# The first microseconds of a decoder layer: x, the first weight chunk and the first product in another order

## The chip, the core and the metric

The kernel runs on one core of a Trainium2 chip. The core has a matrix engine (TensorE, PE in the profile; its weight loads are PEld), VectorE (DVE), ScalarE (ACT), GpSimd (POOL) and SyncE (SP), which here only issues transfers. Each engine works through its own queue in order; they wait for each other by semaphores. The metric is the device time of one launch in microseconds, the median of several runs. Times "on the clock" are counted from the start of the profiled span.

## What is computed

One layer for 512 tokens of width 1024, all in float32: RMSNorm, a combined input projection, a recurrent branch and differential attention side by side, an output projection, a mixture of 64 experts, a gate by a second input, and a last RMSNorm. The change concerns the first lines:

```python
hn = RMSNorm(h)                      # h = x, 512 x 1024
z  = hn @ W_in[l]                    # columns = [rec_x 512 | rec_gate 512 | q 512 | k 512 | v 512]
...
q = partial_rope(q.reshape(B, S, H, 2, dh), cos, sin)
k = partial_rope(k.reshape(B, S, H, 2, dh), cos, sin)
...
lam = (jnp.exp(jnp.sum(lq1.astype(f32) * lk1.astype(f32)))
       - jnp.exp(jnp.sum(lq2.astype(f32) * lk2.astype(f32))) + lam_init)
log_a = -RG_C * r.astype(jnp.float32) * jax.nn.softplus(-rg_lambda.astype(jnp.float32))
```

`cos` and `sin` come from the integer positions; `lam` and the softplus of `rg_lambda` are the "small terms" below.

## The kernel before

Tokens lie in NT = 4 tiles of 128. A product in float32 is made of three products in a faster format: each operand is split into a high part (a rounded copy) and a low part (the operand minus the high part), and the terms low x high, high x high and high x low are added up in one bank of PSUM. In the code `ah`/`al` are the high and low parts of the normalised and transposed x, `wh`/`wl` those of the weights, `wraw` the weights as loaded. `split_products` issues the three matmuls for each of eight blocks of 128 rows: 24 matmuls of 128 x 512 for one "unit", which is one token tile times one chunk of 512 columns of W_in. The chunks come in the order q, k, v, rec_x, rec_gate, then two of the output projection; chunk 0 is q, and its four units are called unit 0 to 3. A chunk is loaded, split and used in four quarters (two of the eight row blocks each).

The head of the program goes like this. SP loads the four tiles of x, the four quarters of chunk 0, then the positions and eighteen small transfers, and only then chunk 1. For each tile t, ScalarE sums the squares of a row (`squares`), VectorE makes the mean (`mean_square`), ScalarE the root (`root`), VectorE the reciprocal and the scaled row (`row`, into `rowbuf`), and TensorE transposes it in two halves of four blocks (`row_T_`). ScalarE copies the first half out of PSUM as high part (`row_evac`); VectorE copies the second half and makes both low parts (`x_evac`). The high parts of the weights are made by ScalarE (`split_hi`), the low parts of quarters 1 and 3 by VectorE and of 0 and 2 by GpSimd (both `split_lo`). All transposes of x stand ahead of the first product, and TensorE waits for all four tiles (`row_lo`, `row_evac_v`) before it.

After that VectorE makes the angles of rope (18 short instructions, which wait for the positions) and the small terms (30 short ones, in a chain, with one wait for two exponentials on ScalarE), and only then, for each unit n of q and k, `rope(n)` on the copy that ScalarE made of the unit, and the copy `evac_qk(n)` of its transpose. On TensorE the transpose `qk_T_(n - 1)` stands behind unit n. Units use PSUM banks 0 and 1 in turn, the transposes of q and k banks 2 and 3, those of x banks 0 to 3.

`row_T_` and the semaphores `row_evac_a` and `row_evac_v` also serve a later stage (n = 1: the rows for the router); there the change only renames.

Of the kernel before, what the change touches and what calls it, by code (L numbers as in the profile page):

```python
# [12 lines left out]
ALU = mybir.AluOpType  # L13
ACT = mybir.ActivationFunctionType
AX_X = mybir.AxisListType.X

P = 128
# [56 lines left out]
def build_layer(nc, x, p, positions, ln_mix, w_in, conv_w, conv_b, w_a, b_a, w_i, b_i, rg_lambda,  # L74
# [3 lines left out]
    with ctx:  # L78
# [226 lines left out]
        row_evac_a = sem("row_evac_a")  # L305
        row_evac_v = sem("row_evac_v")
# [125 lines left out]
        HALVES = 2  # L432
        SH_BANK = (5, 6, 7, 6)
# [71 lines left out]
        def _(eng):  # L505
            for t in range(NT):
                eng.dma_start(h[:, t, :], x_v[t]).then_inc(x_in[t], 16)

            def load_chunk(j):
                for q in range(4):  # L510
                    if j:
                        eng.wait_ge((w_lo_g, w_lo_v)[q % 2], 2 * (j - 1) + q // 2 + 1)
# [12 lines left out]
            with nc.allow_non_contiguous_dma(reason="a number for each token"):  # L525
                eng.dma_start(posi[:, :], positions[0].rearrange("(t p) -> p t", p=P)).then_inc(positions_in, 16)
# [125 lines left out]
        def _(eng):  # L652
# [30 lines left out]
            def row_evac(n, t):  # L683

                eng.wait_ge(row_T, HALVES * (NT * n + t) + 1)
                act.activation((hT if n else ah)[:, 0:4, t * P:(t + 1) * P],
                               PS[:, (2 * t) % 4, :].rearrange("p (c n) -> p c n", n=P), ACT.Copy).then_inc(row_evac_a, 1)


            eng.wait_ge(consts, 1)  # L690
            sqrt_table()
            for t in range(NT):
                eng.wait_ge(x_in[t], 16)
                squares(0, t)
                root(0, t)
                if t:
                    row_evac(0, t - 1)
            split_hi(0, 0)
            row_evac(0, NT - 1)
            for q in range(1, 4):  # L700
                split_hi(0, q)
# [3 lines left out]
            eng.wait_ge(lam_v, 3)  # L705
            act.activation(lam[:, 2:4], lam[:, 0:2], ACT.Exp).then_inc(lam_a, 1)
            act.activation(spt[:, 1, :], spt[:, 0, :], ACT.Exp).then_inc(lam_a, 1)
# [295 lines left out]
        def _(eng):  # L1003
# [18 lines left out]
            def split_lo(j):  # L1022
                for q in (1, 3):
# [3 lines left out]
            def x_evac(t):  # L1027

                tile = slice(t * P, (t + 1) * P)
                PSa, PSb = (PS[:, (2 * t + j) % 4, :].rearrange("p (c n) -> p c n", n=P) for j in range(2))  # L1030
                eng.wait_ge(row_T, HALVES * t + 2)
                ch.link(v.tensor_copy(ah[:, 4:8, tile], PSb))
                v.tensor_tensor(al[:, 4:8, tile], PSb, ah[:, 4:8, tile], ALU.subtract).then_inc(row_evac_v, 1)
                eng.wait_ge(row_evac_a, t + 1)
                v.tensor_tensor(al[:, 0:4, tile], PSa, ah[:, 0:4, tile], ALU.subtract).then_inc(row_lo, 1)

            def row_evac(n, t):
                eng.wait_ge(row_T, HALVES * (NT * n + t) + 2)
                v.tensor_copy(hT[:, 4:8, t * P:(t + 1) * P],
                              PS[:, (2 * t + 1) % 4, :].rearrange("p (c n) -> p c n", n=P)).then_inc(row_evac_v, 1)  # L1040


            for t in range(NT):
                mean_square(0, t)
                row(0, t, rowbuf[:, t, :]).then_inc(row_done, 1)
                if t:
                    x_evac(t - 1)
            x_evac(NT - 1)
            split_lo(0)

# [19 lines left out]


            eng.wait_ge(small_in, 16 * 12)
            for j in range(2):
                v.tensor_tensor_reduce(ljunk[:, j, :], lqk[:, 2 * j, :], lqk[:, 2 * j + 1, :], 1.0, 0.0, ALU.mult, ALU.add,
                                       lam[:, j:j + 1]).then_inc(lam_v, 1)
            L = cols[:, RL, :]
            ch.link(v.tensor_scalar(spt[:, 1, :], L, -1.0, None, ALU.mult))
            ch.link(v.tensor_tensor(spt[:, 0, :], L, spt[:, 1, :], ALU.min))
            ch.link(v.tensor_scalar(cols[:, SP8, :], spt[:, 1, :], 0.0, None, ALU.max))
            eng.sem_inc(lam_v, 1)  # L1080
            eng.wait_ge(lam_a, 2)

            ch.link(v.tensor_tensor(lam[:, 0:1], lam[:, 3:4], lam[:, 2:3], ALU.subtract))
            ch.link(v.tensor_scalar(lam[:, 0:1], lam[:, 0:1], LAM_INIT, None, ALU.subtract))

            y0, s0, s2, acc = spt[:, 1, :], spt[:, 0, :], spt[:, 2, :], spt[:, 3, :]
            ch.link(v.tensor_scalar(s0, y0, 2.0, None, ALU.add))
            ch.link(v.reciprocal(s0, s0))
            ch.link(v.tensor_tensor(s0, s0, y0, ALU.mult))
            ch.link(v.tensor_tensor(s2, s0, s0, ALU.mult))  # L1090
            ch.link(v.tensor_scalar(acc, s2, 1.0 / 17, 1.0 / 15, ALU.mult, ALU.add))
            for d in (13, 11, 9, 7, 5, 3, 1):
                ch.link(v.tensor_tensor(acc, acc, s2, ALU.mult))
                ch.link(v.tensor_scalar(acc, acc, 1.0 / d, None, ALU.add))
            ch.link(v.tensor_tensor(acc, acc, s0, ALU.mult))
            ch.link(v.scalar_tensor_tensor(out=cols[:, SP8, :], in0=acc, scalar=2.0, in1=cols[:, SP8, :],
                                           op0=ALU.mult, op1=ALU.add))
            ch.link(v.tensor_scalar(cols[:, SP8, :], cols[:, SP8, :], RG_C, None, ALU.mult))
            ch.link(v.tensor_scalar(gsub[:, :], gsub[:, :], 1.0 - LAM_INIT, None, ALU.mult))

# [483 lines left out]
        def _(eng):  # L1584
# [28 lines left out]
            for j in range(4):  # L1613
                split_lo(j)
# [68 lines left out]
        def _(eng):  # L1683
# [3 lines left out]
            def row_T_(n, t, src):  # L1687

                for j in range(HALVES):
                    b = (2 * t + j) % 4  # L1690
                    if t >= 2:
                        eng.wait_ge((row_evac_a, row_evac_v)[j], NT * n + t - 1)
# [6 lines left out]
            for t in range(NT):  # L1699
                eng.wait_ge(row_done, t + 1)  # L1700
                row_T_(0, t, rowbuf[:, t, :])
            eng.wait_ge(row_evac_v, NT)
            eng.wait_ge(row_lo, NT)

            def split_products(bank, j, pairs, first, last):

                for q in range(4):
                    if first:
                        eng.wait_ge((w_lo_g, w_lo_v)[q % 2], 2 * j + q // 2 + 1)
# [132 lines left out]
            def router(t):  # L1842
                eng.wait_ge(row_evac_a, NT + t + 1)
                eng.wait_ge(row_evac_v, NT + t + 1)
# [272 lines left out]
```

## Time and profile before

| | us |
|---|---|
| median of 3 runs | 1111.62 |
| lowest, highest | 1111.08, 1113.11 |
| the profiled execution | 1116.29 |
| its span | 1114.7 |

| engine | busy us | share of the span |
|---|---|---|
| TensorE | 1025.4 | 92% |
| VectorE | 819.0 | 73% |
| ScalarE | 583.1 | 52% |
| GpSimd | 191.8 | 17% |

The durations below come from the profiled execution, whose own time is 4.67 us above the median of the runs. An engine that is not the last to be ready may idle at no cost, so the shares say little about a change in one stage: the timelines of that stage and the chain of waits through it do.

### The profile page before, as it was taken

To read this page: it belongs to the slowest core of one execution; us is meant where nothing else is said; L and a number is where in the kernel's file an instruction comes from. 1 tells how busy PE (TensorE), PEld (TensorE's weight loads), DVE (VectorE), ACT (ScalarE), POOL (GpSimd) and SP (SyncE) were. 2 spreads that over 40 slices of the span, in tenths; PEclk is the share of its full clock that TensorE was granted. 3 is DMA by queue.
4 is the path that set the end of the run, shared out by engine and by line. 5 is a ranking of instruction groups with operands and counts; after the bars stand their busy time and mean duration, and the time that the engine had idled before them with its cause. 6 is when DMAs were issued, how large, how long until landed. Compare 5 with 4: busy or idle time off the path is not lost.

```text
span 1114.7 us, 14857 instructions
## 1 busy us (share of the span) xinstructions
PE 1025.4 (92%) x4502; PEld 736.4 (66%) x4503; DVE 819.0 (73%) x1364; ACT 583.1 (52%) x812; POOL 191.8 (17%) x173
## 2 busy tenths in 40 slices
PE   4999687689978999999999999999999999988796
PEld 3787456567536677777777776777777777755384
DVE  6644877673678787887788787878877787854896
ACT  4223875512125566556556655655565566544546
POOL 3111210320011122122212211221221122111000
PEclk8999988699998999999999999999999999989798
DMA  7332020323217899999999988998898899976951
GB/s 215 108 100 76 1 76 0 127 119 132 95 35 315 306 354 374 361 360 367 364 350 369 349 353 347 343 358 331 349 353 328 345 370 371 394 314 258 390 192 76
DMA packets 69521, 290.60 MB, mean 261 GB/s; under 512 B 22384, under 2 KB 22896, under 8 KB 43376
## 3 DMA queue, kind: packets, MB, share of 16 engines
q1 hardware_dynamic: 50192, 255.54, 60.2%
q0 software_dynamic: 19008, 33.60, 8.0%
q10 hardware_dynamic: 288, 1.05, 0.3%
q8 instruction: 18, 0.29, 0.1%
q14 instruction: 15, 0.12, 0.0%
HBM read 286.97 MB, written 38.80 MB: 292 GB/s over the span
## 4 chain that ended last, share of the span: by engine, by line
PE 76%; DVE 15%; ACT 5%; issue 3%; DMA 0%; POOL 0%; DVEq 0%; ACTq 0%
PE PS L1978 21%; PE PS L1956 11%; PE PS L1958 11%; PE PS L1957 11%; PE PS L1943 5%; PE PS L1712 3%; PE PS L1713 3%; PE PS L1714 3%; PE PS L1966 2%; DVE wl L1025 2%; DVE h L1513 1%; DVE h L1512 1%; PE PS L1853 1%; PE PS L2046 1%; PE PS L1918 1%
## 5 line engine op out<-in xcount | busy, mean ns | idle before, releaser
L1330 DVE TENSOR_TENSOR ul<-RU,uh 128x2048 fp32r<-128x2048 f32 x132 | 296.6, 2289 | 48.2 <-ACT uh L853 48.2
L853 ACT ACTIVATE uh<-RU 128x2048 fp32r<-128x2048 f32 x132 | 246.2, 1926 | 5.1 <-issue 5.1
L1978 PE MATMUL PS<-WD,WK 128*128 128x512 f32 x528 | 240.2, 598 | 4.3 <-issue 3.9
L1956 PE MATMUL PS<-ul,xgh 128*128 128x512 f32 x528 | 213.5, 404 | 0.0
L1958 PE MATMUL PS<-uh,xgl 128*128 128x512 f32 x528 | 207.5, 393 | 0.0
L1957 PE MATMUL PS<-uh,xgh 128*128 128x512 f32 x528 | 206.4, 391 | 0.0
L1978 PEld LDWEIGHTS PS<-WD,WK 128*128 128x128 f32 x528 | 100.9, 191 | 106.3 <-issue 100.7
L1643 POOL DMA_INDIRECT routed<-WK,ixd x66 | 68.0, 1030 | 525.2 <-DVE WK L1346 496.1
L841 ACT ACTIVATE xgh<-PS 128x512 fp32r<-128x512 f32 x132 | 71.7, 595 | 96.0 <-PE PS L1943 95.9
L1346 DVE TENSOR_SCALAR WK<-PS,wgt 128x512 f32<-128x512 f32 x66 | 49.6, 751 | 93.4 <-PE PS L1978 93.4
L1958 PEld LDWEIGHTS PS<-uh,xgl 128*128 128x128 f32 x528 | 99.7, 189 | 22.2
L1957 PEld LDWEIGHTS PS<-uh,xgh 128*128 128x128 f32 x528 | 100.1, 190 | 19.3
L1956 PEld LDWEIGHTS PS<-ul,xgh 128*128 128x128 f32 x528 | 100.5, 190 | 18.4
L889 ACT ACTIVATE WK<-PS,wgt 128x512 f32<-128x512 f32 x66 | 45.3, 687 | 93.9 <-PE PS L1978 91.3
L1943 PEld LDWEIGHTS PS<-ident,WK 128*128 128x128 f32 x528 | 68.6, 190 | 33.4 <-issue 30.6
L1323 DVE TENSOR_TENSOR xgl<-PS,xgh 128x512 fp32r<-128x512 f32 x132 | 84.4, 681 | 1.2 <-ACT xgh L841 0.9
L1635 POOL DMA_INDIRECT WK<-hf_rows,ixg x66 | 68.2, 1033 | 93.5 <-issue 60.0
L875 ACT ACTIVATE WK<-PS 128x256 f32<-128x256 f32 x66 | 25.3, 383 | 97.0 <-PE PS L1958 97.0
L1943 PE MATMUL PS<-ident,WK 128*128 128x128 f32 x528 | 69.4, 275 | 1.6 <-DVE xtab L1470 0.8
L1712 PE MATMUL PS<-wl,ah 128*128 128x512 f32 x160 | 65.7, 411 | 5.5 <-POOL wl L1611 3.0
L1713 PE MATMUL PS<-wh,ah 128*128 128x512 f32 x160 | 63.7, 398 | 0.0
L1714 PE MATMUL PS<-wh,al 128*128 128x512 f32 x160 | 63.5, 397 | 0.0
(271 smaller groups left out, 1365.0 us busy)
## 6 DMA issues: line engine op xcount, KB each, us to landing
RU<-in_w_dram SPq DMA_DIRECT2D x132, 1024.0 KB, 7.9
WD<-in_w_dram SPq DMA_DIRECT2D x66, 1024.0 KB, 11.9
TL<-routed SPq DMA_DIRECT2D x16, 1024.0 KB, 7.4
wraw<-in_w_in_dram SPq DMA_DIRECT2D x20, 512.0 KB, 4.7
wraw<-in_w_out_dram SPq DMA_DIRECT2D x8, 512.0 KB, 4.6
TL<-in_w_ple_gate_dram SPq DMA_DIRECT2D x2, 2048.0 KB, 11.1
h<-in_x_dram SPq DMA_DIRECT2D x4, 512.0 KB, 6.9
swu<-in_ws_dram SPq DMA_DIRECT2D x2, 1024.0 KB, 5.9
```

The source lines that it names most:

```text
L841: act.activation(xgh[:, s % 2, 4 * j:4 * j + 4, :], PS[:, 2 + j, :].rearrange("p (c n) -> p c n", n=P), ACT.Copy).then_inc(tx_evac, 1)
L853: act.activation(up_half(uh[w][:, :], g), up_half(RU[:, w, :], g), ACT.Copy).then_inc(up_hi, 1)
L1323: v.tensor_tensor(xgl[:, s % 2, 4 * j:4 * j + 4, :], PS[:, 2 + j, :].rearrange("p (c n) -> p c n", n=P), xgh[:, s % 2, 4 * j:4 * j + 4, :] ...
L1330: v.tensor_tensor(up_half(ul[w][:, :], g), up_half(RU[:, w, :], g), up_half(uh[w][:, :], g), ALU.subtract).then_inc(up_lo, 1)
L1712: pe.matmul(PS[:, bank, :], ahi, blo, start=(q == 0 and n == 0), stop=False)
L1713: pe.matmul(PS[:, bank, :], ahi, bhi, start=False, stop=False)
L1714: mm = pe.matmul(PS[:, bank, :], alo, bhi, start=False, stop=end)
L1943: mm = pe.transpose(PS[:, 2 + j, c * P:(c + 1) * P], xg[:, s % 2, :].rearrange("p (q c) -> p c q", c=KC)[:, 4 * j + c, :], ident[:, :])
L1956: pe.matmul(up_bank(s % 2), xh, up_cols(ul[w][:, :], c), start=(c == 0), stop=False)
L1957: pe.matmul(up_bank(s % 2), xh, up_cols(uh[w][:, :], c), start=False, stop=False)
L1958: mm = pe.matmul(up_bank(s % 2), xl, up_cols(uh[w][:, :], c), start=False, stop=(c == KC - 1))
L1978: mm = pe.matmul(PS[:, 6 + n, :], hTe[:, s % 2, c, :], wdn[w][:, c, n * BANK:(n + 1) * BANK], start=(c == 0), stop=(c == FC - 1))
```

## The change

Nothing that is computed changes; instructions of the head are moved between engines and places.

- SP: the positions are loaded first, then tiles 0 and 1 of x, quarters 0 and 1 of chunk 0, tile 2, quarters 2 and 3, tile 3, and then the small transfers as before.
- VectorE: the angles of rope come first. Then rows 0 and 1, the low parts of tile 0, the low parts of weight quarters 0 and 1, row 2, quarters 2 and 3, the low parts of tile 1, row 3. The low parts of tiles 2 and 3 stand ahead of rope(0) and rope(1), and the small terms behind the first `evac_qk`.
- GpSimd no longer splits chunk 0; its first chunk is chunk 1. The counts that others wait for (`low_done`) follow.
- ScalarE: it copies both halves of x out of PSUM (`x_hi`), so VectorE only subtracts (`x_lo_`). Tiles 2 and 3 are copied behind the copies of units 0 and 1, and the two exponentials of the small terms stand behind unit 1.
- TensorE: only tiles 0 and 1 are transposed ahead of the products; tile 2 behind unit 0, tile 3 behind unit 1. Each unit of chunk 0 waits for its own tile. The transposes of x use banks 4 to 7.

TensorE before, the end of the transposes of x (line 1694, the last tile, in two halves) and the first three matmuls of unit 0:

```order
L1694 MATMUL PS<-ident,WK 128x128 [waits row_evac_a,row_done]
L1694 MATMUL PS<-ident,WK 128x128 x3
L1694 MATMUL PS<-ident,WK 128x128 [waits row_evac_v]
L1694 MATMUL PS<-ident,WK 128x128 x3
L1712 MATMUL PS<-wl,ah 128x512 [waits w_lo_g,row_lo,row_evac_v]
L1713 MATMUL PS<-wh,ah 128x512
L1714 MATMUL PS<-wh,al 128x512
```

TensorE now, from the last matmuls of unit 0 to the first of unit 1 (line 1725 transposes x, lines 1744 to 1746 are the three matmuls):

```order
L1744 MATMUL PS<-wl,ah 128x512
L1745 MATMUL PS<-wh,ah 128x512
L1746 MATMUL PS<-wh,al 128x512
L1725 MATMUL PS<-ident,WK 128x128 [waits row_lo,row_done]
L1725 MATMUL PS<-ident,WK 128x128 x3
L1725 MATMUL PS<-ident,WK 128x128 [waits row_lo]
L1725 MATMUL PS<-ident,WK 128x128 x3
L1744 MATMUL PS<-wl,ah 128x512 [waits row_lo]
```

Before, 32 transposes stood ahead of the first product and the product waited for all of x; now the eight of tile 2 stand between units 0 and 1, and a unit waits for the count of its own tile.

VectorE before, from the parts of the last tile of x to the first instruction of the rope angles:

```order
L1032 CAST ah<-PS 128x4x128 [waits row_T]
L1033 TENSOR_TENSOR al<-PS,ah 128x4x128 [waits dve_steps]
L1035 TENSOR_TENSOR al<-PS,ah 128x4x128 [waits row_evac_a]
L1025 TENSOR_TENSOR wl<-wraw,wh 128x1024 [waits w_hi] x2
L1054 CAST posf<-posi 128x4 [waits positions_in]
```

VectorE now, from the low parts of tile 0 to those of tile 1:

```order
L1055 TENSOR_TENSOR al<-PS,ah 128x4x128 [waits row_half0]
L1055 TENSOR_TENSOR al<-PS,ah 128x4x128 [waits row_half1]
L1050 TENSOR_TENSOR wl<-wraw,wh 128x1024 [waits w_hi] x2
L1034 TENSOR_SCALAR rstd<-ssq 128x1 [waits ssq_done]
L1039 RECIPROCAL rstd<-rstd 128x1 [waits root_done]
L1044 SCALAR_TENSOR_TENSOR WK<-h,rstd,gain 128x1024 [waits gain_in,dve_steps]
L1050 TENSOR_TENSOR wl<-wraw,wh 128x1024 [waits w_hi] x2
L1055 TENSOR_TENSOR al<-PS,ah 128x4x128 [waits row_half0]
```

The copy of x (line 1032) is gone from VectorE, the low parts of the weights are four rows instead of two and stand ahead of rows 2 and 3's further steps, and the rope angles are no longer behind them.

The diff, without renamings, the small terms (moved as a block into `small_terms`, unchanged) and the stage of the router:

```diff
+        X_BANK = 4
...
+        def low_done(j, q):
+            if j == 0:
+                return w_lo_v, q + 1
+            in_pool = 2 * (j - 1) + q // 2 + 1
+            return (w_lo_v, in_pool + 4) if q % 2 else (w_lo_g, in_pool)
...
         @block.sync
         def _(eng):
-            for t in range(NT):
+            with nc.allow_non_contiguous_dma(reason="a number for each token"):
+                eng.dma_start(posi[:, :], positions[0].rearrange("(t p) -> p t", p=P)).then_inc(positions_in, 16)
+
+            def load_x(t):
                 eng.dma_start(h[:, t, :], x_v[t]).then_inc(x_in[t], 16)
...
-            load_chunk(0)
+            load_x(0)
+            load_x(1)
+            load_chunk(0, (0, 1))
+            load_x(2)
+            load_chunk(0, (2, 3))
+            load_x(3)
...
+            def x_hi(t):
+                for j, half_done in enumerate((row_half0, row_half1)):
+                    eng.wait_ge(row_T, HALVES * t + j + 1)
+                    act.activation(ah[:, 4 * j:4 * j + 4, t * P:(t + 1) * P],
+                                   PS[:, X_BANK + (2 * t + j) % 4, :].rearrange("p (c n) -> p c n", n=P), ACT.Copy).then_inc(half_done, 1)
...
             eng.wait_ge(consts, 1)
             sqrt_table()
-            for t in range(NT):
...
+            x_norm(0)
+            x_norm(1)
+            x_hi(0)
             split_hi(0, 0)
...
+            split_hi(0, 1)
+            x_norm(2)
+            split_hi(0, 2)
+            split_hi(0, 3)
+            x_hi(1)
+            x_norm(3)
             eng.wait_ge(rope_ready, 1)
...
+                if n < 2:
+                    x_hi(n + 2)
+                if n == 1:
+                    eng.wait_ge(lam_v, 3)
+                    act.activation(lam[:, 2:4], lam[:, 0:2], ACT.Exp).then_inc(lam_a, 1)
+                    act.activation(spt[:, 1, :], spt[:, 0, :], ACT.Exp).then_inc(lam_a, 1)
...
+            def x_lo_(t):
+                for j, half_done in enumerate((row_half0, row_half1)):
+                    eng.wait_ge(half_done, t + 1)
+                    v.tensor_tensor(al[:, 4 * j:4 * j + 4, t * P:(t + 1) * P],
+                                    PS[:, X_BANK + (2 * t + j) % 4, :].rearrange("p (c n) -> p c n", n=P),
+                                    ah[:, 4 * j:4 * j + 4, t * P:(t + 1) * P], ALU.subtract).then_inc(row_lo, 1)
...
+            x_row(0)
+            x_row(1)
+            x_lo_(0)
+            split_lo(0, (0, 1))
+            x_row(2)
+            split_lo(0, (2, 3))
+            x_lo_(1)
+            x_row(3)
...
+                if n < 2:
+                    x_lo_(n + 2)
                 if n < 2 * NT:
                     rope(n)
                 if n:
                     evac_qk(n - 1)
+                if n == 1:
+                    small_terms()
...
-            for j in range(4):
+            for j in range(1, 4):
                 split_lo(j)
...
-            for t in range(NT):
+            def x_T(t):
                 eng.wait_ge(row_done, t + 1)
                 row_T_(0, t, rowbuf[:, t, :])
-            eng.wait_ge(row_evac_v, NT)
-            eng.wait_ge(row_lo, NT)
+
+            x_T(0)
+            x_T(1)
...
+                if j == 0:
+                    eng.wait_ge(row_lo, HALVES * (t + 1))
...
+                if n < 2:
+                    x_T(n + 2)
```

## Rows read from the trace of the kernel before

**Rows 1.** Windows, all engines: stretch, length, busy (count) by engine, clock, DMA, GB/s.

```profile
16.60:23.00 6.40, 1.97 (x8) 1.59 (x9) 5.89 (x11) 4.60 (x7) 2.77 (x2) 0.50 0.46 30
23.00:26.90 3.90, 3.70 (x8) 2.50 (x9) 3.90 (x2) 1.75 (x2) 1.96 (x1) 0.51 0.73 175
36.26:38.32 2.06, 0.41 (x5) 0.42 (x5) 1.82 (x12) 0.60 (x1) 0.00 (x0) 1.00 0.00 0
360.00:980.00 620.00, 619.04 (x2784) 443.00 (x2783) 491.57 (x722) 361.88 (x420) 125.82 (x122) 1.00 0.92 355
```

**Rows 2.** Chain that ended last, in order of time: start, us, what.

```profile
7.84 1.30 DVE WK L1019
...
22.90 4.28 DVE wl L1025 x2
...
37.91 0.66 PE PS L1732 x4
```

**Rows 3.** Timeline of TensorE: start, us, instruction, [idle before it <- releaser].

```profile
15.14 1.16 PE L1694 MATMUL PS<-ident,WK 128*128 128x128 f32 x8 [2.17 <-DVE WK L1019]
18.88 1.97 PE L1694 MATMUL PS<-ident,WK 128*128 128x128 f32 x8 [2.58 <-DVE WK L1019]
23.00 0.77 PE L1712 MATMUL PS<-wl,ah 128*128 128x512 f32 x1 [2.15 <-DVE al L1035]
...
25.27 0.63 PE L1714 MATMUL PS<-wh,al 128*128 128x512 f32 x1
...
30.65 0.39 PE L1712 MATMUL PS<-wl,ah 128*128 128x512 f32 x1
...
35.87 0.39 PE L1714 MATMUL PS<-wh,al 128*128 128x512 f32 x1
...
38.32 0.48 PE L1712 MATMUL PS<-wl,ah 128*128 128x512 f32 x1
```

**Rows 4.** SP's issues of x and positions, transfers by landing, queue q1 from 17 to 20.

```profile
5.13 0.67 SPq L526 DMA_DIRECT2D posi<-in_positions_dram  x1
L507 SPq DMA_DIRECT2D h<-in_x_dram x4: 398/420/739, 0.8 to 2.2; - x4
DMA to landing us min/median/max: 5.2/6.9/8.1
posi<-in_positions_dram SPq DMA_DIRECT2D x1, 2.0 KB, 11.2
cols<-in_conv_b_dram SPq DMA_DIRECT2D x1, 2.0 KB, 5.9
cols<-in_b_a_dram SPq DMA_DIRECT2D x1, 2.0 KB, 2.4
q1 hardware_dynamic: 2655, 0.01, 47.3%
```

**Rows 5.** Timeline of VectorE: rope tables, first and last row; rope(0), first row.

```profile
27.10 0.16 DVE L1054 CAST posf<-posi 128x4 f32<-128x4 int32 x1
...
29.70 0.20 DVE L1069 TENSOR_SCALAR ang<-ang 128x64 f32<-128x64 f32 x1
...
36.82 0.22 DVE L1111 TENSOR_TENSOR MX<-MX,cs 128x64 f32<-128x64 f32 x1
```

**Rows 6.** Timelines of VectorE and ScalarE on the first tiles of x.

```profile
7.22 0.15 DVE L1009 TENSOR_SCALAR rstd<-ssq 128x1 f32<-128x1 f32 x1 [7.10 <-ACT WK L663]
...
10.40 0.60 ACT L686 ACTIVATE ah<-PS 128x512 fp32r<-128x512 f32 x1 [0.98 <-PE PS L1694]
...
11.26 0.69 DVE L1032 CAST ah<-PS 128x512 fp32r<-128x512 f32 x1 [0.31 <-PE PS L1694]
...
17.69 1.05 ACT L681 ACTIVATE wh<-wraw 128x1024 fp32r<-128x1024 f32 x1
```

**Rows 7.** Line 1025 (VectorE, min/median/max of two) and GpSimd's split beside it.

```profile
L1025 DVE TENSOR_TENSOR wl<-wraw,wh x2: 1212/2218/3224, 22.8 to 26.0; 128x1024 fp32r<-128x1024 f32 x2
22.60 2.37 POOL L1611 TENSOR_TENSOR wl<-wraw,wh 128x1024 fp32r<-128x1024 f32 x1 [1.42 <-ACT wh L681]
```

More of the change, by code:

```diff
@@ L505, in _, with load_chunk @@
         def _(eng):
-            for t in range(NT):
+            with nc.allow_non_contiguous_dma(reason="a number for each token"):
+                eng.dma_start(posi[:, :], positions[0].rearrange("(t p) -> p t", p=P)).then_inc(positions_in, 16)
+            def load_x(t):
                 eng.dma_start(h[:, t, :], x_v[t]).then_inc(x_in[t], 16)
-            def load_chunk(j):
-                for q in range(4):
+            def load_chunk(j, quarters=range(4)):
+                for q in quarters:
                     if j:
-                        eng.wait_ge((w_lo_g, w_lo_v)[q % 2], 2 * (j - 1) + q // 2 + 1)
+                        eng.wait_ge(*low_done(j - 1, q))
                     dst = wraw[:, q, :].rearrange("p (c n) -> p c n", n=BANK) if j < 5 else wraw[:, q, :]
                     eng.dma_start(dst, quarter(j, q)).then_inc(raw_in[q], 16)
-            load_chunk(0)
+            load_x(0)
[4 more added lines that the diff above has]
+            load_x(3)
             def small(dst, src):
@@ L523, in rows @@
                 eng.dma_start(dst, src.to_broadcast([P, src.shape[1]])).then_inc(small_in, 16)
-            with nc.allow_non_contiguous_dma(reason="a number for each token"):
-                eng.dma_start(posi[:, :], positions[0].rearrange("(t p) -> p t", p=P)).then_inc(positions_in, 16)
             for j, v in enumerate((lq1, lk1, lq2, lk2)):
@@ L685, in row_evac, with x_norm @@
                 eng.wait_ge(row_T, HALVES * (NT * n + t) + 1)
[L686 to L691, printed above, removed]
-            for t in range(NT):
+                act.activation(hT[:, 0:4, t * P:(t + 1) * P],
+                               PS[:, (2 * t) % 4, :].rearrange("p (c n) -> p c n", n=P), ACT.Copy).then_inc(row_half0, 1)
+            def x_hi(t):
[3 more added lines that the diff above has]
+                                   PS[:, X_BANK + (2 * t + j) % 4, :].rearrange("p (c n) -> p c n", n=P), ACT.Copy).then_inc(half_done, 1)
+            def x_norm(t):
                 eng.wait_ge(x_in[t], 16)
@@ L1020, in row, with split_lo, x_row @@
                                               in1=gain_f if n == 3 else gain[:, :], op0=ALU.mult, op1=ALU.mult)
-            def split_lo(j):
-                for q in (1, 3):
+            def split_lo(j, quarters=(1, 3)):
+                for q in quarters:
                     eng.wait_ge(w_hi, 4 * j + q + 1)
                     v.tensor_tensor(wl[:, q, :], wraw[:, q, :], wh[:, q, :], ALU.subtract).then_inc(w_lo_v, 1)
[L1027 to L1035, printed above, removed]
+            def x_lo_(t):
[4 more added lines that the diff above has]
+                                    ah[:, 4 * j:4 * j + 4, t * P:(t + 1) * P], ALU.subtract).then_inc(row_lo, 1)
+            def x_row(t):
+                mean_square(0, t)
+                row(0, t, rowbuf[:, t, :]).then_inc(row_done, 1)
             def row_evac(n, t):
@@ L1087, in _ @@
[L1087 to L1094, printed above, removed]
@@ new lines, in _, with small_terms @@
+            x_row(2)
+            split_lo(0, (2, 3))
+            x_lo_(1)
+            x_row(3)
+            def small_terms():
+                eng.wait_ge(small_in, 16 * 12)
+                for j in range(2):
+                    v.tensor_tensor_reduce(ljunk[:, j, :], lqk[:, 2 * j, :], lqk[:, 2 * j + 1, :], 1.0, 0.0, ALU.mult, ALU.add,
+                                           lam[:, j:j + 1]).then_inc(lam_v, 1)
+                L = cols[:, RL, :]
+                ch.link(v.tensor_scalar(spt[:, 1, :], L, -1.0, None, ALU.mult))
+                ch.link(v.tensor_tensor(spt[:, 0, :], L, spt[:, 1, :], ALU.min))
+                ch.link(v.tensor_scalar(cols[:, SP8, :], spt[:, 1, :], 0.0, None, ALU.max))
+                eng.sem_inc(lam_v, 1)
+                eng.wait_ge(lam_a, 2)
+                ch.link(v.tensor_tensor(lam[:, 0:1], lam[:, 3:4], lam[:, 2:3], ALU.subtract))
+                ch.link(v.tensor_scalar(lam[:, 0:1], lam[:, 0:1], LAM_INIT, None, ALU.subtract))
+                y0, s0, s2, acc = spt[:, 1, :], spt[:, 0, :], spt[:, 2, :], spt[:, 3, :]
+                ch.link(v.tensor_scalar(s0, y0, 2.0, None, ALU.add))
+                ch.link(v.reciprocal(s0, s0))
+                ch.link(v.tensor_tensor(s0, s0, y0, ALU.mult))
+                ch.link(v.tensor_tensor(s2, s0, s0, ALU.mult))
+                ch.link(v.tensor_scalar(acc, s2, 1.0 / 17, 1.0 / 15, ALU.mult, ALU.add))
+                for d in (13, 11, 9, 7, 5, 3, 1):
+                    ch.link(v.tensor_tensor(acc, acc, s2, ALU.mult))
+                    ch.link(v.tensor_scalar(acc, acc, 1.0 / d, None, ALU.add))
+                ch.link(v.tensor_tensor(acc, acc, s0, ALU.mult))
+                ch.link(v.scalar_tensor_tensor(out=cols[:, SP8, :], in0=acc, scalar=2.0, in1=cols[:, SP8, :],
+                                               op0=ALU.mult, op1=ALU.add))
+                ch.link(v.tensor_scalar(cols[:, SP8, :], cols[:, SP8, :], RG_C, None, ALU.mult))
+                ch.link(v.tensor_scalar(gsub[:, :], gsub[:, :], 1.0 - LAM_INIT, None, ALU.mult))
@@ L1689, in row_T_ @@
                 for j in range(HALVES):
-                    b = (2 * t + j) % 4
-                    if t >= 2:
-                        eng.wait_ge((row_evac_a, row_evac_v)[j], NT * n + t - 1)
+                    b = (2 * t + j) % 4 + (0 if n else X_BANK)
+                    if t >= 2 and n == 0:
+                        eng.wait_ge(row_lo, HALVES * (t - 2) + j + 1)
+                    elif t >= 2:
+                        eng.wait_ge((row_half0, row_half1)[j], NT * n + t - 1)
                     for c in range(4):
```

47 lines of the change are left out of this document (8 added, 39 removed).

## Prediction

> **What bounds the kernel now.** I read the windows by stage first. Over more than half of the span, from 360 to 980 us, TensorE is busy 619 of 620 us [rows 1]. Such a stretch takes as long whenever TensorE enters it: an earlier entry moves the end by as much, unless a later stage takes it back. So the question is when the first product (24 matmuls for each of four token tiles, "units" 0 to 3 of the q columns) runs without a hole. The chain of waits shows which engine decides that [rows 2]: it passes from the rows of x (7.84) through the low parts of the weights (22.90) and the small work after them, nearly all on VectorE, and enters TensorE only with the first transpose of q at 37.91. The timeline of TensorE shows the two holes that this leaves [rows 3]: the first product starts at 23.00, and between the end of unit 1 (35.87 + 0.39 = 36.26) and that transpose it waits 1.65 us. I measure the change by one number: when unit 2's first product starts, 38.32 before.
>
> **The start of x: d later.** In SP's queue the positions now go first. Their issue took 0.67 us [rows 4], so tile 0 of x, issued at 0.79 and landed 5.2 us later (5.99), is issued 0.67 later. The positions are 512 numbers of 4 bytes; where small transfers ran alone, 2655 packets took 47.3% of the DMA time in 3 us [rows 4], so 512 packets cost 512/2655 x 0.473 x 3 = 0.27 us of all engines. Top: 0.67 + 0.27 = 0.94 us. Bottom: 0, since the gain row from ScalarE's queue fills the engines meanwhile and then no longer competes with x. I take d = 0.5, the middle, as no row has this pair. The Trainium skill (DMA: Bandwidth & Descriptors, Rules for kernel authors) says that a transfer with a strided last dimension is cut into one descriptor per element, which speaks against putting this one ahead of x; the packet count agrees. The rope tables, 2.8 us of VectorE from 27.10 to 29.90 [rows 5], now run before x arrives, and cost nothing if the positions land by 7.22 (the first mean on VectorE [rows 6]) - 2.8 = 4.4 us; a small transfer with nothing large ahead landed in 2.4 us [rows 4], here 3.2 on the clock.
>
> The order of the large transfers costs nothing: tile 0 of x landed at 5.99 and tile 3 at 2.2 + 8.1 = 10.3, 1.4 us apart [rows 4]. At that pace the quarters of w now land at about 9.0, 10.3, 13.3 and 14.7 and tiles 2 and 3 at 11.9 and 16.1 (plus d), each over a microsecond ahead of its reader below.
>
> **The first product: 8.3 us sooner.** Times without d. Up to the first transpose nothing changes. ScalarE reads the first half at 10.40 as before, and now the second too, at 11.26, where VectorE's copy started [rows 6]. A step of this size takes 0.60 and the next one overlaps its end by some 0.1, so the high part of weight quarter 0 runs 11.76 to 12.81 (1.05 [rows 6]), quarter 1 to 13.8. VectorE does the two low parts of x until 12.6 (0.69 each, as the copy [rows 6]) and starts the low part of quarter 0 at 12.9.
>
> How long is that? The two rows of this chunk took 3.22 and 1.21 us on VectorE [rows 7]. The first began at 22.82, while GpSimd worked on its own quarter from 22.60 to 24.97, and ended 1.07 after that; the second ran alone. With all four quarters on VectorE, GpSimd has nothing to do here, so I take 1.21; the mean of the two, 2.22, is a rival. Quarter 0 is ready at 14.1, the first product starts at 14.2 + d = 14.7, against 23.00. Quarter 1 follows at 15.3. Then tile 2: its squares 13.7 to 14.9 (1.2 from landing to mean at 5.99 and 7.22), the mean on VectorE when quarter 1 is done, the root at 15.4, the row 15.8 to 17.1 (1.30 [rows 2]). ScalarE meanwhile makes the high quarters 2 and 3 (to 16.5 and 17.5), VectorE the low ones to 18.2 and 19.4, the low parts of tile 1 to 20.6, row 3 to 22.4.
>
> **Unit 0: 7.3 us.** The granted clock was 0.50 before 23.00 and still 0.51 up to 26.9 [rows 1]; from 30.65 to 35.87 the products stand (35.87 - 30.65)/23 = 0.227 us apart [rows 3]. It rose 3.9 us after the first product of a burst with small holes. At 1.2 GHz the products are (25.27 - 23.00)/5 = 0.45 apart [rows 3]. Again 3.9 us low holds some 9 products, and 15 x 0.227 = 3.4 us follow. Quarter 2 is then asked for at 18.8 (ready 18.2) and quarter 3 at 20.1 (ready 19.4), so the burst has no hole. Bounds: at full clock throughout, the low parts set the pace (quarter 3 at 19.4 + 6 x 0.227, 0.7 less); at low clock throughout it is 24 x 0.45 = 10.8, 3.5 more.
> [...]
>
> **What comes between the products: 2.3 us.** The eight transposes of tile 2 now stand behind unit 0 and those of tile 3 behind unit 1: 1.16 us each in the faster row, 1.97 in the slower one at clock 0.50 [rows 1, 3]. They lay in the wait before 23.00; now they lie on TensorE's path. I take 1.16 twice; low clock for the first adds 0.8 at most. Their rows (17.1 and 22.4) are long ready.
>
> **The hole at 36.26: 1.65 us gone.** It was there because rope(0), at 36.82, stood behind the small terms on VectorE, which followed the tables at 29.90: 6.9 us [rows 5]. Now rope(0) needs the sine table (ScalarE, after root 3: 22.5), the copy of unit 0 and tile 2's low parts, together about 26 + d, while its transpose is due at 29.8. The small terms stand behind the first copy of q and finish near 39.7; rope(2), for unit 2, then ends at 40.7, before unit 3 ends (42.0). ScalarE's copy of unit 2 queues behind its wait for the small terms (near 34), 2 us before it is due. Next late would be VectorE's first low part of chunk 1, which can start 0.4 us later after unit 3's reads than before; a GpSimd quarter held it until then anyway, as in the 3.22 row, so 0, at most 0.4. The loads of chunk 1 leave SP behind the same small transfers as before and are first read while unit 3 runs, over ten us later: 0.
>
> **Sum.** Unit 2's first product: 14.7 + 7.3 + 1.16 + 24 x 0.227 + 1.16 + 0.41 (the q transpose) = 30.2, against 38.32: 8.1 us sooner. On the profiled execution's own 1116.29 us (span 1114.7) that is 1108.2; it was 4.67 slower than the median of the runs, so on 1111.62 it is 1103.5, 0.73% less.
>
> **Rivals.**
> (1) The low parts take 2.2 us on VectorE whoever else works. Then quarter 1 is ready at 17.2, row 2 at 19.1, quarter 3 at 23.3 + d; TensorE does the last six products from 23.9 (1.4 at full clock, 2.7 at half), and unit 2 starts between 33.5 and 34.8: 4.2 us gained, 1107.4. Against it: the one row without GpSimd. 8%.
> (2) The positions hold up the head. conv_b, 512 small packets too, took 5.9 us to land [rows 4]. If tile 0 of x lands only 5.2 after that, d is 5.9, and 8.6 - 5.9 = 2.7 is left: 1108.9. At the positions' own 11.2 us [rows 4], the rope tables end at 14.8, VectorE is 7.6 late, and 1.0 is left: 1110.6. For it: rows of 4-byte packets. Against it: conv_b stood behind a larger transfer of that kind, the positions behind all of x and the first weights. 6%.
> (3) Slower: TensorE stays at 1.2 GHz. If the clock rises neither in unit 0 nor in unit 1, the price is 3.5 + 24 x 0.223 = 5.4 + 2 x 0.81 + 0.4 for the q transpose = 10.9 against the 8.1 gained: 1114.4. It is slower by over 0.2% from the end of tile 3's transposes on (10.5). For it: from 16.6 to 23.0, with 1.97 us of work in it, the clock stayed at 0.50 [rows 1]. Against it: the rise after 3.9 us. 3%.
> (4) A later stage takes back most of it, by a wait that I don't see: 5%, between 1106 and 1114. That the change doesn't do what it says is excluded by TensorE's new order, where products stand between the transposes.
>
> **How the numbers follow.** The forecast has 78%. Its own bounds: d from 0 to 0.94 (-0.5, +0.4), unit 0 from -0.7 to +3.5, the first transposes +0.8, and some 0.3 between medians of runs: 1102.0 to 1108.2. This holds the forecast nearly whole and half of (1), 8 in 10 together. The 0.2% (2.2 us) is about what a measurement of this kernel can tell from no change. Faster by more: the forecast, (1) and two thirds of (2), 90%; within: the rest of (2), a part of (3) and (4), 6%; slower by more: 4%.
>
> **What would show it.** First product near 14.7; low parts of chunk 0 at 1.2 us each on VectorE with GpSimd idle; no hole between the four quarters of unit 0; the transposes of tiles 2 and 3 between units 0 and 2; the first transpose of q without a wait; unit 2 at 30.2. The prediction is wrong if tile 0 of x starts its squares later than 7 us, if a low part takes over 2 us, or if unit 2 is 8 us earlier and the end is not.

## The result, and the profile after

| | before | changed |
|---|---|---|
| median, us (22 runs each) | 1111.59 | 1108.49 |
| lowest, highest | 1106.33, 1116.28 | 1105.71, 1111.89 |
| the profiled execution, its span | 1116.29, 1114.7 | 1107.59, 1106.0 |

The ratio is 0.9972, 95% interval 0.9961 to 0.9984: 0.28% faster, 3.1 us where 8.1 were forecast. The sign was right, the size not. "Head" below means the program up to the transposes of q behind unit 4; "end" means the time of the whole launch. Line numbers have moved. In the changed kernel 1725 transposes x, 1744 to 1746 are the three matmuls, 1764 transposes q, 1050 and 1640 make low parts of weights on VectorE and GpSimd, 1136 to 1141 are the six instructions of `rope`.

TensorE's timeline of the changed kernel (columns as in [rows 3], to which it answers):

```profile
10.24 3.58 PE L1725 MATMUL PS<-ident,WK 128*128 128x128 f32 x16 [10.24 <-DVE WK L1044]
15.16 0.47 PE L1744 MATMUL PS<-wl,ah 128*128 128x512 f32 x1 [1.34 <-DVE wl L1050]
...
19.16 0.50 PE L1744 MATMUL PS<-wl,ah 128*128 128x512 f32 x1 [1.01 <-DVE wl L1050]
...
22.03 1.04 PE L1725 MATMUL PS<-ident,WK 128*128 128x128 f32 x8
22.82 0.48 PE L1744 MATMUL PS<-wl,ah 128*128 128x512 f32 x1
...
28.39 1.04 PE L1725 MATMUL PS<-ident,WK 128*128 128x128 f32 x8
29.26 0.60 PE L1764 MATMUL PS<-ident,MX 128*128 128x128 f32 x4
29.62 0.47 PE L1744 MATMUL PS<-wl,ah 128*128 128x512 f32 x1
...
35.19 0.60 PE L1764 MATMUL PS<-ident,MX 128*128 128x128 f32 x4
...
40.87 0.39 PE L1746 MATMUL PS<-wh,al 128*128 128x512 f32 x1
43.78 0.69 PE L1764 MATMUL PS<-ident,MX 128*128 128x128 f32 x4 [2.52 <-DVE MX L1141]
44.20 0.71 PE L1744 MATMUL PS<-wl,ah 128*128 128x512 f32 x1
...
45.12 0.63 PE L1746 MATMUL PS<-wh,al 128*128 128x512 f32 x1
45.55 0.63 PE L1744 MATMUL PS<-wl,ah 128*128 128x512 f32 x1
...
51.37 0.60 PE L1764 MATMUL PS<-ident,MX 128*128 128x128 f32 x4
```

Up to 29.62 the head goes in outline as forecast, but for a hole of 1.01 us in unit 0: transposes of tiles 2 and 3 between the units, the first transpose of q without a wait, unit 2 at 29.62 instead of 38.32, 8.7 us sooner. Then, at 41.26 (40.87 + 0.39), TensorE stops for 2.52 us. The transpose of q behind unit 3 waits for the last instruction of rope(2). After the stop the products of unit 4 stand 0.43 apart (45.12 to 45.55) instead of 0.227.

Windows of the changed kernel (columns as in [rows 1], to which they answer):

```profile
15.16:22.03 6.87, 5.86 (x25) 4.52 (x26) 6.26 (x11) 5.17 (x11) 0.00 (x0) 1.00 0.54 40
36.26:38.32 2.06, 2.06 (x11) 1.70 (x10) 1.68 (x12) 1.04 (x1) 0.00 (x0) 1.00 0.00 0
41.10:43.78 2.68, 0.16 (x1) 0.00 (x0) 2.65 (x5) 1.54 (x2) 2.38 (x1) 1.00 0.62 190
43.78:47.50 3.72, 3.72 (x12) 3.07 (x13) 3.69 (x10) 0.00 (x0) 0.00 (x0) 0.57 0.24 55
```

The stretch in which TensorE had been nearly idle in the old head (36.26 to 38.32, busy 0.41) is full now. The new hole is the third row: TensorE 0.16 us busy, VectorE busy for 2.65 and GpSimd for 2.38 of the 2.68. In the fourth, behind it, the granted clock is 0.57.

What VectorE and GpSimd do there, from the timeline of all engines:

```profile
38.42 2.40 POOL L1640 TENSOR_TENSOR wl<-wraw,wh 128x1024 fp32r<-128x1024 f32 x1 [33.88 <-ACT wh L694]
38.52 0.15 DVE L1125 TENSOR_SCALAR gsub<-gsub 128x1 f32<-128x1 f32 x1
...
38.71 2.19 DVE L1136 TENSOR_TENSOR MX<-MX,cs 128x64 f32<-128x64 f32 x1
...
40.83 0.21 DVE L1137 TENSOR_TENSOR MX<-MX,cs 128x64 f32<-128x64 f32 x1
...
41.09 0.21 DVE L1139 TENSOR_TENSOR MX<-MX,cs 128x64 f32<-128x64 f32 x1
41.14 2.38 POOL L1640 TENSOR_TENSOR wl<-wraw,wh 128x1024 fp32r<-128x1024 f32 x1 [0.32 <-ACT wh L694]
41.34 2.25 DVE L1140 TENSOR_TENSOR MX<-MX 128x64 f32<-128x64 f32 x1
...
43.52 0.21 DVE L1141 TENSOR_TENSOR MX<-MX 128x64 f32<-128x64 f32 x1
```

GpSimd makes the low parts of chunk 1's quarters 0 and 2, starting at 38.42 and 41.14. The small terms end at 38.67 (38.52 + 0.15), so rope(2) begins just then. Its first instruction takes 2.19 us where the same one took 0.22 in rope(0) [rows 5], and ends at 40.90, 0.08 after GpSimd's quarter (40.82). The next three, begun between the two quarters, take 0.21 each. L1140, begun 0.20 after GpSimd's second quarter, takes 2.25 and ends at 43.59, 0.07 after that quarter (43.52). An instruction with a single tensor as input (L1125, of 128 x 1) ran in 0.15 beside the first quarter. The chain of waits of the changed kernel (columns as in [rows 2]) goes through these two:

```profile
38.71 2.19 DVE MX L1136
41.34 2.25 DVE MX L1140
43.78 0.69 PE PS L1764 x4
```

The price: from 35.19 to 43.78 the transposes of q stand 8.59 us apart, and 7.59 from there to 51.37, against 5.93 between 29.26 and 35.19. That is 2.66 + 1.66 = 4.3 us, the second part from the low clock. Before, the same transpose behind unit 4 stood here:

```profile
55.79 0.60 PE L1732 MATMUL PS<-ident,MX 128*128 128x128 f32 x4
```

So the head is only 55.79 - 51.37 = 4.4 us sooner there.

### The profile page after: what moved, and what is told of

It reads as the page before. It is cut to its first block, busy times and chain, and to the rows that moved or that the text cites. A ratio compares the mean times of both kernels' runs of the same rounds, so it can differ in the third digit from the quotient of the medians.

```text
span 1106.0 us, 14859 instructions
## 1 busy us (share of the span) xinstructions
PE 1023.1 (93%) x4502; PEld 736.4 (67%) x4503; DVE 818.2 (74%) x1362; ACT 585.1 (53%) x816; POOL 186.4 (17%) x171
## 4 chain that ended last, share of the span: by engine, by line
PE 79%; DVE 12%; ACT 5%; issue 3%; POOL 1%; DMA 0%; DVEq 0%; ACTq 0%
PE PS L2014 21%; PE PS L1992 11%; PE PS L1994 11%; PE PS L1993 11%; PE PS L1979 5%; PE PS L1744 3%; PE PS L1745 3%; PE PS L1746 3%; PE PS L2002 2%; DVE wl L1050 1%; PE PS L2113 1%; PE PS L2114 1%; PE PS L2115 1%; PE PS L1889 1%; PE PS L1954 1%
```

## The experiments

Theory A: GpSimd's quarters of chunk 1 hold the two-operand instructions of rope(2), and this, with the clock's fall, takes back about 4 us. A2: the small terms alone, with rope(2) behind them, are too late, whoever else works. B: the head of the one profiled execution was luck; in another, unit 0 runs at the low clock and unit 2 starts near 33. C: what is missing is lost in a later stage. "Transposes of q" below are L1764's groups of four, behind units 1, 2, 3, 4; the expectations call the last of these groups "unit 5's", as unit 5 follows it.

**The changed kernel again**, no edit.

> The changed kernel once more, for a second profile of it. Theory A (collision): rope(2) on VectorE is held up by GpSimd's low parts of chunk 1, so the transposes of q tile 2 wait some 2.5 us again (they start near 43.8 instead of 41.1), whatever the clock does; unit 5's transposes come near 51.4, 4.4 us sooner than before, and the ratio stays near 0.997. Theory B (unit 0 was lucky): in another execution TensorE is at 1.2 GHz in unit 0, unit 2 starts near 33 instead of 29.6. Theory C (a later stage): unit 5's transposes come 4.4 us sooner and the rest differs by the granted clock alone.

Measured: 1108.33 us, ratio 0.9968 (0.9950 to 0.9986). Its timelines of VectorE, GpSimd and TensorE:

```profile
38.20 2.40 POOL L1640 TENSOR_TENSOR wl<-wraw,wh 128x1024 fp32r<-128x1024 f32 x1 [33.65 <-ACT wh L694]
38.50 2.19 DVE L1136 TENSOR_TENSOR MX<-MX,cs 128x64 f32<-128x64 f32 x1
...
41.13 2.26 DVE L1140 TENSOR_TENSOR MX<-MX 128x64 f32<-128x64 f32 x1
...
43.58 1.11 PE L1764 MATMUL PS<-ident,MX 128*128 128x128 f32 x4 [2.54 <-DVE MX L1141]
```

The two held instructions, GpSimd's quarter and the wait repeat to 0.02 us, and unit 0 starts at 14.93 at full pace again: the wait was no accident, and B falls for this head. C is taken up at the end of the next section.

**Small terms later**, with both exponentials, behind unit 4.

```diff
-                if n == 1:
+                if n == 4:
                     eng.wait_ge(lam_v, 3)
...
-                if n == 1:
+                if n == 4:
                     small_terms()
```

> The change, with the small terms behind unit 4 instead of unit 1 on VectorE, and the two exponentials on ScalarE likewise. Theory A: rope(2) then runs near 36, before GpSimd's first low part of chunk 1 (38.4); the transposes of q tile 2 start at 41.1 without a wait, unit 4 at 41.5 and at full clock, unit 5's transposes near 47.0 (51.4 in the change); 4 us below the change, near 1104, ratio near 0.993. Theories B and C: as the change, 1108, ratio 0.997.

Measured: 1102.78 us, ratio 0.9910 (0.9876 to 0.9945). Its timelines of VectorE, GpSimd and TensorE:

```profile
35.87 0.23 DVE L1136 TENSOR_TENSOR MX<-MX,cs 128x64 f32<-128x64 f32 x1 [3.49 <-ACT MX L740]
...
38.27 2.40 POOL L1640 TENSOR_TENSOR wl<-wraw,wh 128x1024 fp32r<-128x1024 f32 x1 [33.74 <-ACT wh L694]
39.58 2.17 DVE L1050 TENSOR_TENSOR wl<-wraw,wh 128x1024 fp32r<-128x1024 f32 x1 [2.08 <-ACT wh L694]
...
40.96 0.60 PE L1764 MATMUL PS<-ident,MX 128*128 128x128 f32 x4
```

Rope(2) is done before GpSimd starts, and the transposes of q stand at 29.11, 35.04, 40.96 and 46.92 without a wait: 8.9 us sooner than before at the last. GpSimd now meets VectorE's own quarter (2.17 us, and 2.78 for the next), but rope(3) still ends 0.9 us ahead of its reader. So the place of the small terms is at least a part of the cause; A and A2 both fit.

**Chunk 1's low parts all on VectorE**, the small terms where the change put them.

```diff
-            if j == 0:
-                return w_lo_v, q + 1
-            in_pool = 2 * (j - 1) + q // 2 + 1
-            return (w_lo_v, in_pool + 4) if q % 2 else (w_lo_g, in_pool)
+            if j <= 1:
+                return w_lo_v, 4 * j + q + 1
+            in_pool = 2 * (j - 2) + q // 2 + 1
+            return (w_lo_v, in_pool + 8) if q % 2 else (w_lo_g, in_pool)
...
-                    split_lo(n // NT + 1)
+                    split_lo(n // NT + 1, range(4) if n == NT - 1 else (1, 3))
...
-            for j in range(1, 4):
+            for j in range(2, 4):
                 split_lo(j)
```

> The change, with all four low parts of chunk 1 on VectorE and none on GpSimd; the small terms stay where the change put them. Theory A (GpSimd's quarters hold up rope(2)): rope(2) starts at 38.7 as in the change but takes 1.05 us, ends at 39.8, the transposes at 41.1 don't wait, unit 4 near 41.6; the same 4 us below the change, ratio near 0.993. Rival A2 (VectorE's queue alone is too long, since the small terms stand before rope(2)): the wait at 41.1 stays or grows, as VectorE gets 2.3 us more work; ratio 0.997 or above.

Measured: 1104.09 us, ratio 0.9930 (0.9909 to 0.9951). Its timelines of VectorE and TensorE:

```profile
38.41 0.23 DVE L1136 TENSOR_TENSOR MX<-MX,cs 128x64 f32<-128x64 f32 x1
...
39.07 0.23 DVE L1140 TENSOR_TENSOR MX<-MX 128x64 f32<-128x64 f32 x1
...
39.95 4.62 DVE L1050 TENSOR_TENSOR wl<-wraw,wh 128x1024 fp32r<-128x1024 f32 x4
...
40.81 0.60 PE L1764 MATMUL PS<-ident,MX 128*128 128x128 f32 x4
```

Rope(2) starts 0.3 us before it did in the change, as the whole head does here, and still behind the small terms; but with GpSimd idle it takes 1.03 us (38.41 to 39.22 + 0.22), and the transposes behind unit 3 don't wait. A2 falls, A is shown: neither the late place nor GpSimd's quarters do harm alone, only both at once.

**The kernel before again**, one execution.

> The kernel before once more, for a second profile of it. If the head is not a matter of luck, unit 2 starts at 38.3 and unit 5's transposes near 55.8 again, as the small terms on VectorE set them; what differs between its two profiles lies after 100 us, in the stretches where the granted clock is 0.50 (86 us in the first profile), by some 4 us, as the first was 4.7 us above the median.

Measured: 1112.56 us, span 1111.0. The transposes of q stand at 37.94, 43.91, 49.82 and 55.81, within 0.03 us of the first profile, while the span is 3.7 us shorter. So the head repeats to hundredths, and the spans of single profiles scatter by as much as the gain: sizes are read here from the head and from medians.

**The kernel before, with only its small terms behind unit 4** (the block and the two exponentials moved).

> The kernel before with one part of the change alone, in the place that e2 showed to be free: the small terms (and the two exponentials) behind unit 4. Reading of the hole at 36.26 as the price of the small terms: rope(0) ends near 32.4, the transposes of q tile 0 start at 36.3 without a wait, unit 2 at 36.7 instead of 38.3, no collision with GpSimd (its first low part of chunk 1 starts near 45.5, rope(2) near 43.2): 1.65 us less, 1110, ratio 0.9985. Rival (the hole is set by something else, such as unit 0's copy or the sine table): unit 2 stays at 38.3.

Measured: 1112.01 us, ratio 0.9983 (0.9961 to 1.0004). The first transpose of q stands at 36.12 without a wait (before: 37.91 after 1.65), the one behind unit 4 at 53.94, 1.9 us sooner. The hole at 36.26 was the small terms' doing, as the prediction said; alone its removal can't be told from no change in the time. The line of the first transpose:

```profile
36.12 0.60 PE L1736 MATMUL PS<-ident,MX 128*128 128x128 f32 x4
```

**Quarters 0 and 2 of chunk 0 back on GpSimd**, on top of the small terms later.

The counts in `low_done` follow and are left out here.

```diff
...
-            split_lo(0, (0, 1))
+            split_lo(0, (1,))
             x_row(2)
-            split_lo(0, (2, 3))
+            split_lo(0, (3,))
...
-            for j in range(1, 4):
+            for j in range(4):
                 split_lo(j)
```

> e2 with quarters 0 and 2 of chunk 0 back on GpSimd. If a GpSimd quarter (2.4 us) holds up VectorE's next low part: the first product starts near 16.1 instead of 15.0, quarter 3's part ends near 22.3 instead of 20.1, unit 2 starts 1.9 us later than in e2 (near 31.4), time 2 us above e2. Rival (two engines share the work, so it is faster): unit 2 at 29.5 or sooner.

Measured: 1106.73 us, ratio 0.9938 (0.9919 to 0.9957). Its timelines of VectorE, GpSimd and TensorE:

```profile
13.67 2.35 POOL L1637 TENSOR_TENSOR wl<-wraw,wh 128x1024 fp32r<-128x1024 f32 x1 [9.14 <-ACT wh L691]
14.57 2.53 DVE L1047 TENSOR_TENSOR wl<-wraw,wh 128x1024 fp32r<-128x1024 f32 x1 [1.20 <-ACT wh L691]
...
16.16 0.47 PE L1741 MATMUL PS<-wl,ah 128*128 128x512 f32 x1 [2.40 <-POOL wl L1637]
```

VectorE's quarter, begun beside GpSimd's, ends 1.08 after it (17.10 against 16.02), as in [rows 7]; alone it takes 1.2. The first transpose of q stands at 31.30 instead of 29.11: 2.2 us of the head is what the change gains by keeping GpSimd off chunk 0. In the time the intervals of the kernels with and without it overlap.

**The positions on ScalarE's queue behind the gain row**, on top of the small terms later.

```diff
-            with nc.allow_non_contiguous_dma(reason="a number for each token"):
-                eng.dma_start(posi[:, :], positions[0].rearrange("(t p) -> p t", p=P)).then_inc(positions_in, 16)
...
             load_gain(ln_mix)
+            with nc.allow_non_contiguous_dma(reason="a number for each token"):
+                eng.dma_start(posi[:, :], positions[0].rearrange("(t p) -> p t", p=P)).then_inc(positions_in, 16)
```

> e2 with the positions issued on ScalarE's queue behind the gain row, so that x is first on SP's queue again. If the positions' place ahead of x is what made tile 0 later: its squares start near 6.0 to 6.3 instead of 7.0, the rope tables no longer end after them, the first product starts near 14.2 and unit 2 near 28.7 instead of 29.5; 0.8 us below e2, which the times can hardly tell, the profile can. Rival (the positions cost the same in any queue): squares at 7.0.

Measured: 1109.25 us, ratio 0.9975 (0.9952 to 0.9999). The transfers' view and VectorE's timeline:

```profile
posi<-in_positions_dram ACTq DMA_DIRECT2D x1, 2.0 KB, 8.8
```

```profile
10.08 0.17 DVE L1070 CAST posf<-posi 128x4 f32<-128x4 int32 x1 [9.96 <-DMA posi<-in_positions_dram]
...
13.40 1.28 DVE L1043 SCALAR_TENSOR_TENSOR WK<-h,rstd,gain 128x1024 f32<-128x1024 f32 x1
```

The squares of tile 0 start at 6.18 instead of 6.68, so x did gain what the positions had cost it. But the positions land 8.8 us after their issue, the angles hold VectorE until 12.88, and row 0 starts at 13.40; the first transpose of q stands at 33.87, 4.8 us later than with the positions first. My expectation missed. This is the mechanism of the second rival, the positions holding up the head, in another queue.

**Small terms later, once more**, since its first measurement had six runs.

> The change with the small terms and the two exponentials behind unit 4, the same kernel as in the earlier run of it, since that had few runs and a wide interval. Theory A (GpSimd's quarters of chunk 1 held VectorE's rope): the q transposes stand without a wait near 29.1, 35.0, 41.0 and 46.9, and the ratio to the kernel before lies between 0.990 and 0.994. Rival (the low time was scatter): the same head, but a ratio near the change's own 0.997.

Measured: 1105.35 us against 1112.0, ratio 0.9935 (0.9909 to 0.9960). The transposes of q stand at 29.13, 35.06, 40.98, 46.97. Its TensorE timeline shows another start:

```profile
14.88 0.76 PE L1744 MATMUL PS<-wl,ah 128*128 128x512 f32 x1 [1.23 <-DVE wl L1050]
...
15.87 0.63 PE L1746 MATMUL PS<-wh,al 128*128 128x512 f32 x1
16.30 0.63 PE L1744 MATMUL PS<-wl,ah 128*128 128x512 f32 x1
```

Here unit 0 began with products 0.43 apart and had no hole before quarter 2; the other run began at 0.23 apart and waited 1.03 us there. Both reach the first transpose of q within 0.02 us: slow products and the hole cover each other.

**Both cures together.**

> Both cures together: small terms behind unit 4, and the low parts of chunk 1 all on VectorE. Theory A (both cure the one collision of rope(2) with GpSimd): nothing adds up; the q transposes stand as with either cure alone (29.1, 35.0, 41.0, 46.9, no wait), and the time is within 2 us of the small terms alone. Rival (two losses, of which each cure took one): 2 to 4 us faster than the small terms alone.

Measured: 1104.80 us, ratio 0.9909 (0.9873 to 0.9945). The transposes of q stand at 29.81, 35.74, 41.66 and 47.57, without waits; the first is 0.7 later than expected, since unit 0 ran longer at the slow pace. With either cure the wait is gone, so the head leaves the second nothing to gain, as A has it. The time doesn't decide: the median is 0.6 us below the small terms alone, but the ratios lie 2.9 us apart (0.9909 and 0.9935), which the rival would allow, and their intervals overlap.

What the head gains and what the end gains, side by side. The head's gain is 55.79 less the time of the transpose of q behind unit 4; the end's is (1 - ratio) times the median of before in the same set of runs:

| kernel | head, us | end, us (95%) |
|---|---|---|
| the change | 4.4 | 3.1 (1.8 to 4.3) |
| the change again | 4.7 | 3.6 (1.6 to 5.6) |
| small terms later | 8.9 | 10.0 (6.1 to 13.8) |
| the same again | 8.8 | 7.2 (4.4 to 10.1) |
| chunk 1 on VectorE | 8.9 | 7.8 (5.4 to 10.1) |
| both cures | 8.2 | 10.1 (6.1 to 14.1) |
| GpSimd on chunk 0 | 6.7 | 6.9 (4.8 to 9.0) |
| positions on ScalarE's queue | 4.1 | 2.8 (0.1 to 5.3) |
| before, small terms later | 1.9 | 1.9 (-0.4 to 4.3) |

Within the intervals the end follows the head; only the change's own first row misses, by 0.1 us. The four runs with a head gain above 8 us have intervals that end at or below 0.9960, where the change's begins at 0.9961, so these kernels beat the one before, and the change as first measured. The change's second interval is wider, begins at 0.9950 and overlaps two of the four. The smallest edit, the small terms behind unit 4, is the one to keep.

## Why the prediction was right and wrong

**What bounds the kernel: right within the intervals.** An earlier head moves the end by about as much, as the table shows; what the profiles add to that stands under what stays open. The measure was chosen too early, though: unit 2's start (38.32 to 29.62) was 8.7 us sooner, and the loss came two units behind it. That unit 2 is 8 us earlier and the end is not is the last of the signs of being wrong that the prediction names.

**d: right in kind, in this profile at its top.** The first mean came at 8.19 instead of 7.22 [rows 6]: 0.97, where I had 0.5 with 0.94 as the bound. The six other profiles with the positions first on SP's queue start the squares of tile 0 at 6.57 to 6.69 instead of this one's 7.00, and with the positions moved away they start at 6.18, near the 6.04 of before. So some 0.5 us is the positions' price and the rest is one run's. Tile 0 is issued at 1.30 instead of 0.79, which is the same 0.5. The positions landed near 5.5 on the clock (the first angle began at 5.48), not at 3.2, later than the 4.4 that I had asked for. The last angle began at 8.08 and the squares ended at 8.16 (7.97 + 0.19), so the angles were covered only because x came late too: with the small terms later the squares ended at 7.83 and the mean came at 8.04, behind the angles.

**Low parts at 1.21: right.** The two rows of two took 2.36 and 2.35 us with GpSimd idle. Beside GpSimd's quarter a low part took 2.53, so the first rival's 2.2 us belongs to GpSimd's work, which the change keeps away.

**First product and unit 0: right in the sum, wrong inside.** 15.16 against 14.7, all of it from d (14.2 + 0.97). I expected nine slow products and no hole; the profiled execution had none slow, and a hole of 1.01 us instead: quarter 2 was asked for at 18.15 and ready near 19.1. That the 6.87 us lie close to my 7.3 was luck: the two misses nearly cancel. The granted clock stayed at 1.00 through that hole, and the products stand 0.23 apart on both sides of it. The forecast picture did come in two later profiles (the small terms later once more, and both cures), which began with products 0.43 apart and had no hole: 7.02 and 7.69 us (14.88 to 21.90 and to 22.57). What decides between the two starts stays open.

**Transposes between products: right.** They took 0.79 (22.03 to 22.82) and 0.87 us (28.39 to 29.26) of TensorE's path; I had 1.16 twice. The first transpose of q had no wait.

**The step that failed** is this one: "The small terms stand behind the first copy of q and finish near 39.7; rope(2), for unit 2, then ends at 40.7, before unit 3 ends (42.0)." The small terms ended at 38.67, sooner than that, and rope(2), which I had at 1.0 us, took 5.0 (38.71 to 43.73), and unit 3 had ended at 41.26. The price of a meeting of rope(2) with GpSimd was put at nothing, and the "0, at most 0.4" behind it was for VectorE's low parts alone. It measured 2.66 us of waiting and 1.66 of low clock. The row that told it was in front of me: [rows 7] shows a two-operand instruction of VectorE that ends only after GpSimd's. I used it for the low parts of the weights and not for the small instructions next to them, and I didn't ask when GpSimd's chunk 1 would now run. Before, rope(2) was done 1.4 us ahead of GpSimd's chunk 1:

```profile
44.72 0.23 DVE L1111 TENSOR_TENSOR MX<-MX,cs 128x64 f32<-128x64 f32 x1 [5.14 <-ACT MX L721]
...
45.53 0.22 DVE L1116 TENSOR_TENSOR MX<-MX 128x64 f32<-128x64 f32 x1
...
47.12 2.41 POOL L1611 TENSOR_TENSOR wl<-wraw,wh 128x1024 fp32r<-128x1024 f32 x1 [22.16 <-ACT wh L681]
```

The change brought GpSimd's chunk 1 forward by 8.7 us, to 38.42, but rope(2), behind the small terms, by 6.0 only, to 38.71: the two met. The Trainium skill (SBUF — State Buffer, Who interferes with whom) states that a VectorE instruction with two SBUF inputs contends with a GpSimd instruction that reads SBUF. The trace agrees, with 2.19 against 0.22 us.

The upper bound of the range is 0.3 us short: with the 0.3 between medians its terms (0.4, 3.5, 0.8, 0.3) add up to 1108.5, not 1108.2. The measured 1108.49 lies there by accident, as d came 0.5 longer and unit 0 and the transposes shorter than forecast, and the loss came from a wait that no term holds.

Of the rivals, the fourth came nearest: a wait that I hadn't seen takes back a part, and the time lies between 1106 and 1114. But the wait lies in the head, not in a later stage, and takes half (4.3 of 8.7 us), not most. A smaller loss in a later stage is there too (below). The third, TensorE staying slow, did not happen.

**What stays open.** The change's end gained 1.3 us less than its head, just outside the interval's edge (4.4 against at most 4.3); in its second measurement the head's 4.7 lies inside (1.6 to 5.6). The profiles show that a later stage does take something back. At the products with `ones` (line 1817 before, 1853 now) the head's gain is still there: 212.69 before, 206.92 and 208.45 in the two profiles of the change, 5.8 and 4.2 us sooner. At the start of the long stage, the first product of line 1978 (2014 now), a part is gone:

```profile
354.14 3.60 PE L1978 MATMUL PS<-WD,WK 128*128 128x512 f32 x8
```

```profile
350.99 3.59 PE L2014 MATMUL PS<-WD,WK 128*128 128x512 f32 x8
```

That is 3.2 us sooner, where the head was 4.4. In the second profiles it is 353.69 against 353.83: 0.1 sooner, where the head was 4.7 (against the first before). The small terms later enter the long stage 5.5 to 6.8 us sooner, with 8.8 to 8.9 in the head; only the kernel with the positions on ScalarE's queue lost nothing (5.4 against 4.1). From this point to the end of the span the changed kernels took 754.1 to 757.6 us and the three profiles of the old one, with or without its small terms moved, 757.2 to 760.6, which gives some of it back. No run shows the reason for either. In the change's profile the granted clock from 230 to 260 us is 0.89, where before had 1.00; but with both cures it is 1.00, and that kernel lost as well (4.0 us sooner at the long stage, 8.2 in the head), so the clock of that stretch isn't the whole of it.

## What to carry to other kernels

When a change brings one engine's work forward and pushes another's back, lay the two timelines over each other at the new times: a short instruction then costs what it collides with, here ten times its own duration. Move a chain that nobody needs soon behind everything urgent, not just behind the first urgent step. And measure a change of the head at a point behind the last instruction that it moved.

## What was not expected of the hardware

- A VectorE instruction of 128 x 64 with two operands took 2.19 and 2.25 us beside GpSimd's subtraction, against 0.22 alone. One of one operand took 0.15 beside the same subtraction, but it was of 128 x 1 only.
- The granted clock held at 1.00 through the hole of 1.01 us in unit 0, and was 0.57 over the 3.7 us behind the hole of 2.52. The Trainium skill (TensorE: Matmul & The Clock Gate, HAM oscillation) tells of a kernel whose bursts of matmuls were each cut by a longer wait for data, so that every burst started at the low clock. Here a hole shorter than the burst ahead of it (2.52 us behind unit 3's 5.7) was followed by the low clock too, and the shorter hole was not.
- With the small terms later, the second time, products stood 0.43 apart from 14.88 on, while the clock of that stretch (14.88 to 18.30) is given as 1.00: the spacing of the products tells the pace more surely than the column.
- The same 2 KB of positions landed 4.7 us after issue as the first transfer of SP's queue, 8.8 behind one transfer on ScalarE's, 11.2 behind x and the weights [rows 4].
